# Rows of the contracting stage cast one item later, and the samples' products moved to GpSimd

### What is the reference?

```python
def conv_ffn(x, prev, w_up, conv_w, conv_b, w_down):
    T = x.shape[1]
    gu = x @ w_up                                   # 1024 -> 2 * 2816
    g, u = gu[..., :D_FF], gu[..., D_FF:]
    gfull = jnp.concatenate([prev.astype(g.dtype), g], axis=1)
    gc = conv_b + sum(conv_w[j] * gfull[:, j:j + T] for j in range(CONV_W))
    return (jax.nn.silu(gc) * u) @ w_down, gfull[:, T:]   # 2816 -> 1024
```

### What was edited?

In the contracting stage the iteration in which the rows are cast (`hidden_at`) moves from four items ahead of their use to three. The place of their loads in the DMA queue is now written as 3.5 instead of 2.5 before that iteration. In both layers, the products of the samples' stored rows with the taps of the convolution move from VectorE to GpSimd, and VectorE waits for them before the first convolution that uses them.

```diff
 def hidden_at(c, kt):
-    return max(hidden_free(c, kt), DOWN[c] + kt // 2 - 4)
+    return max(hidden_free(c, kt), DOWN[c] + kt // 2 - 3)
...
                 for kt in range(FT):
-                    at = DOWN[0] - 7 if c == 0 and kt < 4 else hidden_at(c, kt) - 2.5
+                    at = DOWN[0] - 7 if c == 0 and kt < 4 else hidden_at(c, kt) - 3.5
                     todo.append((at, lambda c=c, kt=kt: load_hidden(c, kt)))
...
+            def sample_rows():                       # in the GpSimd block
+                taps_of = lambda i: taps[:, :, i].unsqueeze(2).broadcast_to((P, FT, NS))
+                old, new = state[:, :, 0, :], state[:, :, 1, :]
+                pool.tensor_tensor(old, old, taps_of(0), ALU.mult).then_inc(s_rows, 1)
+                pool.wait_ge(s_rows, 1)
+                pool.tensor_tensor(old, old, taps_of(3), ALU.add).then_inc(s_rows, 1)
+                pool.tensor_tensor(new, new, taps_of(1), ALU.mult).then_inc(s_rows, 1)
+                pool.wait_ge(s_rows, 3)
+                pool.tensor_tensor(old, old, new, ALU.add).then_inc(s_rows, 1)
...
                 if b == 8:
                     pool.wait_ge(s_const, 48)
+                if b == SAMPLES_AT:
+                    sample_rows()
...
                 dve.wait_ge(s_ptap, r + 1)
+                if r == 0:
+                    dve.wait_ge(s_rows, 4)
...
-            def sample_rows():                       # in the VectorE block, the same four operations
...
-                if b == SAMPLES_AT:
-                    sample_rows()
```

More of the change, by code:

```diff
@@ L2280, in norm @@
                     low_x(stage, k)
-            def sample_rows():
[L2285 to L2293, removed]
             if not staged:
```

### What did one profiled run look like?

How to read it: one execution, slowest core, us unless ns; L and a number is a source line. 1 busy time by engine, 2 the same in 40 slices (tenths; PEclk the granted TensorE clock), 3 DMA queues, 4 the chain that set the end, 5 groups by cost and what they waited for, 6 DMA issues and landing times. The chain is left out here.

```text
span 3061.3 us, 55036 instructions
## 1 busy us (share of the span) xinstructions
PE 2969.3 (97%) x20587; PEld 2846.7 (93%) x20587; DVE 1929.4 (63%) x4076; ACT 1505.0 (49%) x3303; POOL 802.8 (26%) x813
## 2 busy tenths in 40 slices
PE   8999999999999989989999999999899999999998
PEld 7999999999999969989999999989799899999997
DVE  3234343343434367878888757679777788886666
ACT  4554555554555534554344434457756544444443
POOL 4444443444444413310000012254343100000012
PEclk9999999999999999999999999999999999999999
DMA  6776777678577465432222555411144322225563
GB/s 228 277 251 233 271 266 248 242 256 298 196 251 265 173 204 178 150 125 90 84 93 83 180 176 176 147 52 54 65 155 144 109 97 97 92 81 178 182 199 122
DMA packets 143848, 518.00 MB, mean 169 GB/s; under 512 B 25392, under 2 KB 69824, under 8 KB 140752
## 3 DMA queue, kind: packets, MB, share of 16 engines
q1 hardware_dynamic: 143072, 513.70, 48.4%
q10 hardware_dynamic: 288, 0.52, 0.0%
q0 software_dynamic: 224, 0.26, 0.0%
HBM read 452.94 MB, written 238.66 MB: 226 GB/s over the span
## 5 line engine op out<-in xcount | busy, mean ns | idle before, releaser
L102 PE MATMUL a_gemm<-x_hi,a_w_hi 128*128 128x352 f32 (+1 forms) x1728 | 561.0, 325 | 12.0 <-DVE x_lo L718 11.9
L103 PE MATMUL a_gemm<-x_lo,a_w_hi 128*128 128x352 f32 (+1 forms) x1728 | 553.9, 321 | 0.0
L104 PE MATMUL a_gemm<-x_hi,a_w_lo 128*128 128x352 f32 (+1 forms) x1728 | 551.6, 319 | 0.0
L102 PE MATMUL bank<-t_t_hi,w_hi 128*128 128x340 f32 (+1 forms) x1376 | 442.6, 322 | 11.5 <-DVE w_lo L2042 11.5
L103 PE MATMUL bank<-t_t_lo,w_hi 128*128 128x340 f32 (+1 forms) x1376 | 438.8, 319 | 0.0
L104 PE MATMUL bank<-t_t_hi,w_lo 128*128 128x340 f32 (+1 forms) x1376 | 438.1, 318 | 0.0
L102 PE MATMUL bank<-x_hi,w_hi 128*128 128x352 f32 (+1 forms) x1152 | 376.9, 327 | 24.2 <-DVE w_lo L2035 15.1
L103 PE MATMUL bank<-x_lo,w_hi 128*128 128x352 f32 (+1 forms) x1152 | 371.3, 322 | 0.0
L104 PE MATMUL bank<-x_hi,w_lo 128*128 128x352 f32 (+1 forms) x1152 | 370.4, 321 | 0.0
L102 PEld LDWEIGHTS a_gemm<-x_hi,a_w_hi 128*128 128x128 f32 x1728 | 326.1, 189 | 14.3 <-issue 9.5
L810 DVE CUSTOM_DVE_ANT_0 a_sp<-a_scores,a_mask 128x128 f32<-128x128 f32 (+1 forms) x384 | 112.1, 348 | 353.4 <-PE a_scores L993 353.3
(11 more groups left out here) (341 smaller groups left out, 6557.7 us busy)
## 6 DMA issues: line engine op xcount, KB each, us to landing
roll<-cache SPq DMA_DIRECT2D x128, 1023.5 KB
raw<-w_down_k SPq DMA_DIRECT2D x110, 512.0 KB, 4.2
raw<-w_up SPq DMA_DIRECT2D x106, 512.0 KB, 3.5
raw<-w_a SPq DMA_DIRECT2D x72, 512.0 KB, 4.0
roll<-cache SPq DMA_DIRECT2D x16, 2044.0 KB
raw<-w_o SPq DMA_DIRECT2D x48, 512.0 KB, 3.5
t_overlay<-w_up SPq DMA_DIRECT2D x34, 512.0 KB, 4.4
h_scr<-rows SPq DMA_DIRECT2D x44, 340.0 KB, 4.4
```

Source lines behind the costliest of these rows:

```text
L102: pe.matmul(out, w_hi, x_hi, start=first, stop=False)
L103: pe.matmul(out, w_hi, x_lo, start=False, stop=False)
L104: return pe.matmul(out, w_lo, x_hi, start=False, stop=last)
```

### What were the times without the change?

| | |
|---|---|
| median of three runs | 3064.04 us (3060.13 to 3066.40) |
| profiled execution | 3063.09 us |
| its span | 3061.3 us |
| TensorE matmul busy | 2969.3 us, 97% |
| VectorE busy | 1929.4 us, 63% |
| ScalarE busy | 1505.0 us, 49% |
| GpSimd busy | 802.8 us, 26% |
| loads of `w_down` blocks, issue to landing | 110, 512 KB each, median 4.2 us |

### What happened to the run time?

Run time went up by 5.0%.

The changed kernel took 3215.77 us (median of four runs, 3210.35 to 3219.85) against 3064.46 us for the kernel before in the same comparison: ratio 1.0496, 95% interval 1.0483 to 1.0509, 151.3 us slower. The profiled execution has a span of 3214.6 us. The forecast was 3212 us.

What follows compares the result with a forecast made beforehand. TensorE paces the contracting stage, but the in-order DMA queue decides: 42 gated blocks times about 3.8 us is 160 us, less some 10 us of existing waits, giving 3212 us, range 3150 to 3245 us; slower 88%.

Steps and rivals of the forecast that it cites:

- The loop: Contracting stage, DMA queue: load, cast, low parts, next load takes 7.5 to 7.85 us, now once per item instead of two.
- 42 held-up blocks: Contracting stage: 6 weight blocks of the first chunk and 9 of each other gated, 21 a layer, about 160 us.
- 10 us of waits that were there already: Contracting stage: some 10 us of existing waits, taken off the 160 us of added time.
- The excess of an item: Contracting stage: each gated block takes 3.7 to 4.0 us more than TensorE needs, counted as about 3.8 us.
- The first held-up block of each chunk: Contracting stage: the first block of each gated run is covered by the lead of two items.
- The samples' products: Four VectorE operations of about 0.34 us a layer, for which nobody waited; moving them is worth nothing countable.
- The other side: Contracting stage: row loads run ahead, loop stays open, half of TensorE's 13.6 us wait goes: 3057 us; faster given 6%.

### Why was the prediction right?

**The main cause.** Row loads and weight loads of the contracting stage share one DMA queue that works in order, and a row load waits there for the low parts of earlier rows. The change made those low parts one item later but left the row loads at their place in the queue. So the weight load behind them could only start after the weight block just ahead of it had been cast: load, cast, rows' casts, rows' low parts, next load. That loop takes 7.0 to 7.4 us in most of its turns (6.8 and 8.6 us at the extremes), and it came to run once for each item of 3.7 to 3.8 us, where before it had served two. The DMA queue's wait for the rows' low parts rose from 136.4 to 270.8 us, ScalarE's wait for loads of weight blocks from 58.3 to 227.8 us, TensorE's wait for their low parts from 13.6 to 113.6 us, and the kernel from 3064.46 to 3215.77 us. It is shown from both sides. With the row loads also moved one place down the queue, and the later casts kept, the kernel took 3060.86 us. With the kernel before left as it was and only the row loads moved one place up, it took 3214.71 us.

The Trainium skill, "DMA: Bandwidth & Descriptors", section "Anatomy of one DMA — SWDGE (gpsimd) path", says that DMA engines do not wait on semaphores and that any such wait is made by the issuing sequencer before the transfer is handed on; the trace agrees, although this queue is a hardware-issued one: a weight load whose slot had been free since 1812.36 us (the end of the low part of the block before it in that slot) is issued at 1820.56, right behind the row loads at 1819.72.

**The loop.** The prediction said that the loop of load, cast, low part and next load would close for every block instead of every second one. That was right, and it was to be had from the kernel before: a cast there at 1797.77 led to a load at 1800.61 and a cast at 1805.62, 7.85 us. The prediction calls this just fitting into two items of 3.82 us; it is 0.2 us more than their 7.64 us, and that cast, after a wait of 2.23 us for its load, came 4.03 us after the one before it. So the loop was at its limit before the change and had nothing to give.

**The terms of the sum.** The forecast was a sum: 42 held-up blocks in both layers at 3.8 us more than an item, 160 us, less 10 us of waits that were there already, 150 us (on top of 3064 us that is 3214; 3212 was stated). The measured 151.3 us meets it, but two terms were off, in opposite ways: the mechanism was right, and that the sum came so close is luck. In effect 48 blocks paid about 3.1 us each, where 42 at 3.6 us net had been forecast. The casts at the ends of the held-up stretches of the first two chunks, in the kernel before (blocks 2 and 8; 27 and 30) and in the one after (blocks 2 and 8; 30); block 21 is cast at 1797.77 before and at 1817.73 us after:

```profile
1727.11 1.03 ACT L1776 CAST w_hi<-raw 128x1024 fp32r<-128x1024 f32 x1
...
1749.93 1.05 ACT L1776 CAST w_hi<-raw 128x1024 fp32r<-128x1024 f32 x1 [2.05 <-DMA raw<-w_down_k]
...
1823.53 1.05 ACT L1776 CAST w_hi<-raw 128x1024 fp32r<-128x1024 f32 x1 [5.08 <-DMA raw<-w_down_k]
...
1836.07 1.03 ACT L1776 CAST w_hi<-raw 128x1024 fp32r<-128x1024 f32 x1
```

```profile
1725.96 1.03 ACT L1776 CAST w_hi<-raw 128x1024 fp32r<-128x1024 f32 x1
...
1769.27 1.04 ACT L1776 CAST w_hi<-raw 128x1024 fp32r<-128x1024 f32 x1 [6.48 <-DMA raw<-w_down_k]
...
1882.23 1.05 ACT L1776 CAST w_hi<-raw 128x1024 fp32r<-128x1024 f32 x1 [2.15 <-DMA raw<-w_down_k]
```

- The excess of an item was put at 3.8 us, or 3.6 us with the 10 us taken off. Measured, it is less. In the first chunk the casts of blocks 2 to 8 are 7.22 us apart after and 3.80 us before, an excess of 3.4 us. In the second chunk, blocks 21 to 30, they are 7.17 us after and 4.26 us before, an excess of 2.9 us. The loop was shorter than estimated (the time from the load's issue to the cast was 4.30 us after, from 1820.56 to 1824.86, against the 5.01 us that the estimate took from the kernel before). And the kernel before was itself held up in the second chunk: one cast there, at 1823.53 us, had waited 5.08 us for its load.
- The first held-up block of each chunk was taken as covered by TensorE's lead of two items, which left 5, 8 and 8 blocks of 6, 9 and 9. In the end the loss is as if that block were not covered: 20.7 us in the first chunk is six times 3.4 us, not five, and 26.6 us in the second is nine times 2.9 us, not eight. Part of it shows in the trace. After the last held-up block of the first chunk, VectorE's low part ended at 1772.83 us, and TensorE released the next cast only at 1779.40, 6.57 us for an item that takes 3.82. TensorE had stood idle from 1770 to 1772 us, and its granted clock was 0.50, the lower level of 1.2 GHz, from 1772 to 1778 us. The last turn of that chunk was also longer than the others, 8.31 us: its load took 5.45 us from issue to cast (1763.82 to 1769.27). A run with matmuls added in the idle gaps of the first chunk took 3214.92 us: the clock stayed at 1.00 inside the stretch and the casts came no faster (7.28 us apart, 6.98 without), but the clock still fell at its end. So the price of that fall is read from the trace, not shown by an experiment.

By chunk, the forecast of 19, 30 and 30 us stands against 20.7, 26.6 and 31.0 us in the first layer.

**The samples' products.** Judged worth nothing either way, and so they were: with them alone moved to GpSimd, the kernel took 3065.69 us, ratio 1.0004 (0.9995 to 1.0013). On GpSimd the operations take 0.72 to 1.38 us against about 0.34 us, and the profile lists nobody who waits for them. The Trainium skill, "GPSIMD Engine Reference", section "3.1 Elementwise — side-by-side cycle accounting", gives a two-operand addition of 2048 fp32 elements as 1.96 times slower there than on VectorE. The plain addition here, of 176 elements, comes close with 724 against 341 ns, 2.1 times; the ones with a broadcast operand were 2.4 to 4 times as long (800 against 334, 1248 against 336, 1380 against 341 ns).

**The other side.** The forecast allowed that the loop might not close and that the later casts would then help a little, to 3057 us. The loop did close. But with the row loads moved along with the casts, the change seems to help a little: 3060.86 us against 3064.90, ratio 0.9983 (0.9973 to 0.9992). TensorE's wait for the weight blocks' low parts fell from 13.6 to 8.1 us in that run, by nearly the half that this branch of the forecast named; that the gain comes from there is not shown.

### What carries over to other kernels?

Where one queue issues loads in order, a load's own wait is also the wait of every load behind it. When a consumer is moved in a software pipeline, follow each wait in the queue to what frees it, and count how many items the loop of load, cast and freeing spans: the loop's time divided by that number must not exceed the time of an item. Here a loop of 7.85 us over two items of 3.82 us was bearable, and one of 7.2 us over a single item was not. One place in the queue, with not one instruction more, cost 150 us (3064.90 to 3214.71 us).

### What was not expected of the hardware?

In the held-up stretch of the first chunk the granted clock, as a mean over windows of 7 us, swung between 1.00 and 0.76, and TensorE's busy time was 5.6 us for the same 24 matmuls that took 4.1 us at 1.00. Inside such a window it fell to its lower level of 1.2 GHz: it was 0.50 from 1758 to 1761 us, after the 3 us from 1755 to 1758, in which TensorE had been busy for 0.34 us. TensorE's busy time in the whole kernel rose from 2969.3 to 3021.5 us for the same number of matmuls, so part of the loss looks like work in the table of busy times: these 52 us and the 100 us more of waiting for low parts are together about the whole 151 us. Yet the clock did not set the pace there: at full clock in the same stretch, in the run with added matmuls, the loop went no faster.
